# A state space branch whose last chunk of each group moves behind the next group's first tile

**Profile.** One profiled execution on the slowest core, in us unless ns is written; L12 is line 12 of the kernel. 1 busy time (PEld: TensorE's weight loads), 2 busy tenths in 40 slices (PEclk: granted clock), 3 DMA queues, 4 the chain that ended last, 5 costly groups with the idle time before them and its releaser, 6 DMA issues.

```text
span 2172.2 us, 23313 instructions
## 1 busy us (share of the span) xinstructions
PE 2007.8 (92%) x9626; PEld 1432.6 (66%) x9626; DVE 1020.2 (47%) x1596; ACT 723.2 (33%) x1156; POOL 230.4 (11%) x273
## 2 busy tenths in 40 slices
PE   7999999999999999899999998899995988888887
PEld 6777788888888888777777865578892322323322
DVE  4467434437666524577888366653344111111113
ACT  4353432335444313554455325552321100101000
POOL 2000000011000002011121041200013111111110
PEclk9999999999999999999999999999996999999999
DMA  7241222243222333133123220122229999999995
GB/s 263 88 136 59 78 78 97 97 155 127 97 97 97 126 107 128 59 130 110 67 87 110 91 93 20 59 78 97 102 77 418 413 423 423 423 423 422 417 417 215
DMA packets 56858, 380.46 MB, mean 175 GB/s; under 512 B 12936, under 2 KB 13192, under 8 KB 23856
## 3 DMA queue, kind: packets, MB, share of 16 engines
q1 hardware_dynamic: 38304, 339.23, 40.1%
q0 software_dynamic: 17872, 38.68, 5.0%
q10 hardware_dynamic: 576, 1.05, 0.2%
HBM read 378.82 MB, written 27.89 MB: 187 GB/s over the span
## 4 chain that ended last, share of the span: by engine, by line
PE 68%; DMA 16%; DVE 11%; ACT 3%; POOL 1%; issue 1%; SPq 0%; DVEq 0%; POOLq 0%; ACTq 0%
PE PS L513 18%; PE PS L514 17%; PE PS L515 17%; DMA AR<-in_wexp 15%; PE PS L1196 5%; PE PS L949 3%; PE PS L1219 1%; DVE AR L1603 1%; PE PS L910 1%; DVE rf L1238 1%; DVE AR L1485 1%; PE PS L1036 1%; PE PS L1023 1%; POOL AR L2655 1%; DVE AR L1596 0%
## 5 line engine op out<-in xcount | busy, mean ns | idle before, releaser
L513 PE MATMUL PS<-rf,rf 128*128 128x512 f32 (+1 forms) x2008 | 767.6, 382 | 9.0 <-DVE rf L1238 8.0
L514 PE MATMUL PS<-rf,rf 128*128 128x512 f32 (+1 forms) x2008 | 755.9, 376 | 0.0
L515 PE MATMUL PS<-rf,rf 128*128 128x512 f32 (+1 forms) x2008 | 755.9, 376 | 0.0
L1238 DVE TENSOR_TENSOR rf<-AR,rf 128x1024 fp32r<-128x1024 f32 (+1 forms) x224 | 285.7, 1281 | 375.2 <-ACT rf L2129 375.1
L513 PEld LDWEIGHTS PS<-rf,rf 128*128 128x128 f32 x2008 | 381.4, 190 | 85.4 <-issue 11.5
L515 PEld LDWEIGHTS PS<-rf,rf 128*128 128x128 f32 x2008 | 380.7, 190 | 69.0
L514 PEld LDWEIGHTS PS<-rf,rf 128*128 128x128 f32 x2008 | 381.2, 190 | 66.9 <-issue 1.2
L2129 ACT ACTIVATE rf<-AR 128x1024 fp32r<-128x1024 f32 (+1 forms) x224 | 243.9, 1099 | 268.5 <-PE PS L515 215.3
L1196 PE MATMUL PS<-AR 128*64 128x512 f32 x1024 | 271.6, 640 | 50.5 <-DMA AR<-in_wexp 49.2
L1196 PEld LDWEIGHTS PS<-AR 128*64 128x64 f32 x1024 | 85.5, 147 | 230.8 <-issue 157.1
L2074 DVE TENSOR_TENSOR AR<-AR,PS 128x256 f32<-128x256 f32 x32 | 13.5, 421 | 358.9 <-ACT AR L2644 358.9
(11 more groups left out here) (331 smaller groups left out, 1808.9 us busy)
## 6 DMA issues: line engine op xcount, KB each, us to landing
AR<-in_wexp SPq DMA_DIRECT2D x62, 2048.0 KB, 35.9
AR<-in_wpack SPq DMA_DIRECT2D x123, 1024.0 KB, 4.9
AR<-in_wexp SPq DMA_DIRECT2D x68, 1024.0 KB, 38.1
AR<-acud POOLq DMA_DIRECT2D x16, 512.0 KB, 4.1
AR<-ya SPq DMA_DIRECT2D x4, 1024.0 KB, 7.9
bvec<-bv POOLq DMA_DIRECT2D x1, 2560.0 KB, 15.7
AR<-in_x SPq DMA_DIRECT2D x4, 512.0 KB, 7.4
AR<-bvec POOLq DMA_DIRECT2D x8, 256.0 KB, 2.9
```

Of the source, the lines that this page charges most:

```text
L513: e.i.matmul(o, ws[0], xs[0], start=start, stop=False)
L514: e.i.matmul(o, ws[0], xs[1], start=False, stop=False)
L515: return e.i.matmul(o, ws[1], xs[0], start=False, stop=stop)
L1238: e.i.tensor_tensor(rounded(p.place + p.width, p.width), src, rounded(p.place, p.width).bitcast(F32), ALU.subtract).then_inc(*tick("w_lo", ...
```

**Old kernel.**

| what | us |
|---|---|
| time, median of 3 runs (lowest to highest) | 2173.44 (2172.63 to 2174.03) |
| the profiled execution's own time | 2173.97 |
| its span in the trace | 2172.2 |
| TensorE busy | 2007.8 (92%) |
| VectorE busy | 1020.2 (47%) |
| ScalarE busy | 723.2 (33%) |

**Computes.**

```python
def ssd_branch(z, xbc, dt_raw, conv_w, conv_b, dt_bias, a_log, d_skip, ssd_norm_g):
    ...
    xbc = jax.nn.silu(xbc)                      # after a causal convolution of width 4
    xs, bm, cm = jnp.split(xbc, [SSD_D_INNER, SSD_D_INNER + G * N], axis=-1)
    ...
    a_cum = jnp.cumsum(dt_c * a.reshape(G, J), axis=2)
    xdt = xs * dt_c[..., None].astype(xs.dtype)
    seg = a_cum[:, :, :, None] - a_cum[:, :, None, :]
    decay = jnp.exp(jnp.where(causal, seg, -jnp.inf)).astype(xs.dtype)
    cb = jnp.einsum('bclgn,bcsgn->bclsg', cm, bm)
    y_diag = jnp.einsum('bclsgj,bcsgjp->bclgjp', cb[..., None] * decay, xdt)
    decay_to_end = jnp.exp(a_cum[:, :, -1:] - a_cum).astype(xs.dtype)
    states = jnp.einsum('bclgn,bclgjp->bcgjpn', bm, xdt * decay_to_end[..., None])
    ...                                         # prev: the state carried from chunk to chunk
    y_off = jnp.einsum('bclgn,bcgjpn->bclgjp', cm, prev) * jnp.exp(a_cum)[..., None].astype(xs.dtype)
    y = (y_diag + y_off + xs * d_skip.reshape(G, J)[:, :, None].astype(xs.dtype)).reshape(b, s, SSD_D_INNER)
    yz = (y * jax.nn.silu(z)).reshape(b, s, G, SSD_D_INNER // G)
    return rms_norm(yz, ssd_norm_g.reshape(G, -1)).reshape(b, s, SSD_D_INNER)
```

**Change tried.** The last chunk's carried part, inner part and turns are issued behind the first convolution tile of the next group, and for the fourth group behind the first quarter of the q projection; VectorE's and ScalarE's shares of that chunk follow in their programs; GpSimd's program is unchanged. The part inside a chunk waits for that chunk's scaled rows (`xd`, g, c) and no longer for those of the last chunk. The additions of a chunk become a function, `chunk_rows`, with the same operations. Lines that are left out of the diff are the old bodies that the new functions repeat.

```diff
@@ -548,8 +548,8 @@
                             m.then_inc(*tick("acc", (name, i)))
                     if u < 3:
                         m.then_inc(*tick("w_read", (name, u)))
-                    if u == 1 and between:
-                        between()
+                    if between:
+                        between(u)
...
@@ -862,13 +862,38 @@
                                 k == 0, k == 7)
                 m.then_inc(*tick("acc", ("zt", g, c)))
 
+            def carried(g, c):
+
+                b, was = banks.take(("of", g, c), ("v_out", ("of", g, c)))
+                e.wait_ge(*at(*was))
+                e.wait_ge(*at("v_out", ("pv", g, c - 1)))
+                e.i.matmul(PS[:, b, :], CT[:, g, 128 * c:128 * c + 128], PV, start=True, stop=True).then_inc(
+                    *tick("acc", ("of", g, c)))
+
+            def inside(g, c):
+
+                eb = EB[:, c % 2, :]
+                b, was = banks.take(("yd", g, c), ("v_out", ("yd", g, c)))
+                e.wait_ge(*at(*was))
+                e.wait_ge(*at("v_out", ("xd", g, c)))
+                e.wait_ge(*at("v_out", ("em", g, c, 1)))
+                for h in range(8):
+                    m = e.i.matmul(PS[:, b, 64 * h:64 * h + 64], eb[:, 128 * h:128 * h + 128],
+                                   XD[:, c, 64 * h:64 * h + 64], start=True, stop=True)
+                m.then_inc(*tick("acc", ("yd", g, c)))
+
             for g in range(4):
                 for j in range(4):
                     conv_tile(f"xs{g}", j, 4 * g + j)
+                    if j == 0 and g:
+
+                        carried(g - 1, 3)
+                        inside(g - 1, 3)
+                        turn(g - 1, 2)
                     if j:
                         xs_rows(g, j - 1)
-                    if j < 2 and g:
-                        turn(g - 1, 2 + j)
+                    if j == 2 and g:
+                        turn(g - 1, 3)
...
@@ -884,38 +909,29 @@
                 m.then_inc(*tick("acc", ("cbm", g)))
                 gate_rows(g, 0)
                 xs_rows(g, 3)
-                for c in range(4):
-                    eb, tc = EB[:, c % 2, :], slice(128 * c, 128 * c + 128)
-                    if c < 3:
-                        gate_rows(g, c + 1)
+                for c in range(3):
+                    gate_rows(g, c + 1)
                     if c:
-                        b, was = banks.take(("of", g, c), ("v_out", ("of", g, c)))
...
-                    if c < 3:
-                        b, was = banks.take(("st", g, c), ("v_out", ("pv", g, c)))
-                        e.wait_ge(*at(*was))
-                        e.wait_ge(*at("a_out", ("br", g)))
-                        e.wait_ge(*at("v_out", ("xe", g, c)))
...
-                    if c in (1, 2):
+                        carried(g, c)
+                    b, was = banks.take(("st", g, c), ("v_out", ("pv", g, c)))
...
+                    e.wait_ge(*at("v_out", ("xe", g, c)))
+                    e.i.matmul(PS[:, b, :], BR[:, c, :], XE[:, c % 2, :], start=True, stop=True).then_inc(
+                        *tick("acc", ("st", g, c)))
+                    if c:
                         turn(g, c - 1)
-                    b, was = banks.take(("yd", g, c), ("v_out", ("yd", g, c)))
-                    e.wait_ge(*at(*was))
-                    e.wait_ge(*at("v_out", ("xd", g, 3)))
-                    e.wait_ge(*at("v_out", ("em", g, c, 1)))
...
-
-            def last_turned():
-                turn(3, 2)
-                turn(3, 3)
-
-            rows("q0", N3, 4, lambda i: ("a_out", ("q0", i)), last_turned)
+                    inside(g, c)
+
+            def last_chunk(u):
+                if u == 0:
+                    carried(3, 3)
+                    inside(3, 3)
+                    turn(3, 2)
+                if u == 2:
+                    turn(3, 3)
+
+            rows("q0", N3, 4, lambda i: ("a_out", ("q0", i)), last_chunk)
...
@@ -1619,17 +1635,51 @@
                     e.i.tensor_tensor(eh, eh, CB[:, 128 * c:128 * c + 128].unsqueeze(1).to_broadcast([128, 4, 128]),
                                       ALU.mult).then_inc(*tick("v_out", ("em", g, c, hh)))
 
-            todo = None
+            def chunk_rows(g, c):
+
+                t1 = T1[:, c % 2, :]
+
+                prior = (g, c - 2) if c > 1 else (g - 1, c + 2)
+                if c:
+                    e.wait_ge(*at("acc", ("of", g, c)))
+                    e.wait_ge(*at("a_out", "exa"))
+                    if prior[0] >= 0:
+                        e.wait_ge(*at("acc", ("yt",) + prior))
+                    e.i.tensor_tensor(h8(t1), h8(ps(("of", g, c))), b4(EXA, c, g), ALU.mult).then_inc(
+                        *tick("v_out", ("of", g, c)))
...
+                e.wait_ge(*at("acc", ("yd", g, c)))
+                if c:
+                    e.wait_ge(*at("v_out", ("of", g, c)))
+                    e.i.tensor_tensor(t1, t1, ps(("yd", g, c)), ALU.add).then_inc(*tick("v_out", ("yd", g, c)))
...
+                e.wait_ge(*at("p_out", ("t2", g, c)))
+                e.wait_ge(*at("v_out", ("yd", g, c)))
+                e.i.tensor_tensor(t1, t1, T2, ALU.add).then_inc(*tick("v_out", ("t1", g, c)))
+                gated(g, c)
+
             for g in range(4):
                 base = PART[f"xs{g}", 0]
                 for j in range(4):
                     lows.upto(e, base + (3, 4, 6, 7 if g < 3 else 6)[j])
                     conv_taps(f"xs{g}", j, 4 * g + j, EB[:, j % 2, 0:512])
+                    if j == 0 and g:
+                        chunk_rows(g - 1, 3)
                     if j:
                         xs_rows(g, j - 1)
-                    if j == 0 and todo:
-                        finish(*todo)
-                        todo = None
+                    if j == 1 and g:
+                        finish(g - 1, 3)
...
@@ -1645,50 +1695,21 @@
                         *tick("v_out", ("xd", g, n)))
                     if n == 0:
                         weigh(g, 0)
-                for c in range(4):
-                    if todo:
-                        finish(*todo)
-                    if c < 3:
-                        exponents(g, c + 1)
-                    t1 = T1[:, c % 2, :]
-
-                    prior = (g, c - 2) if c > 1 else (g - 1, c + 2)
+                for c in range(3):
...
-                    gated(g, c)
-                    todo = (g, c)
-                    if c < 3:
-                        weigh(g, c + 1)
+                        finish(g, c - 1)
+                    exponents(g, c + 1)
+                    chunk_rows(g, c)
+                    weigh(g, c + 1)
+                finish(g, 2)
                 if g < 3:
                     lows.upto(e, base + 9)
             lows.upto(e, PART["q0", 0] + 4)
-            finish(*todo)
-            for u in range(4):
+            chunk_rows(3, 3)
+            ahead("q0", 0)
+            ahead("q0", 1)
+            finish(3, 3)
+            for u in range(2, 4):
                 ahead("q0", u)
 
@@ -2439,20 +2463,20 @@
                 highs.upto(e, base + 8)
                 gates(g, 0)
                 exponents(g, 0)
-                for c in range(4):
-                    if c < 3:
-                        gates(g, c + 1)
-                        exponents(g, c + 1)
-                    if c in (1, 2):
+                for c in range(3):
+                    gates(g, c + 1)
+                    exponents(g, c + 1)
+                    if c:
                         turn(g, c - 1)
                     finish(g, c)
                 if g < 3:
                     highs.upto(e, base + 9)
             highs.upto(e, PART["q0", 0] + 4)
+            finish(3, 3)
+            turn(3, 2)
             for u in range(4):
                 ahead("q0", u)
-                if u == 1:
-                    turn(3, 2)
+                if u == 2:
                     turn(3, 3)
 
```

More of the change, by code:

```diff
@@ L886, in tensor @@
                 xs_rows(g, 3)
-                for c in range(4):
-                    eb, tc = EB[:, c % 2, :], slice(128 * c, 128 * c + 128)
-                    if c < 3:
-                        gate_rows(g, c + 1)
+                for c in range(3):
+                    gate_rows(g, c + 1)
                     if c:
-                        b, was = banks.take(("of", g, c), ("v_out", ("of", g, c)))
-                        e.wait_ge(*at(*was))
-                        e.wait_ge(*at("v_out", ("pv", g, c - 1)))
-                        e.i.matmul(PS[:, b, :], CT[:, g, tc], PV, start=True, stop=True).then_inc(*tick("acc", ("of", g, c)))
-                    if c < 3:
-                        b, was = banks.take(("st", g, c), ("v_out", ("pv", g, c)))
-                        e.wait_ge(*at(*was))
-                        e.wait_ge(*at("a_out", ("br", g)))
-                        e.wait_ge(*at("v_out", ("xe", g, c)))
-                        e.i.matmul(PS[:, b, :], BR[:, c, :], XE[:, c % 2, :], start=True, stop=True).then_inc(
```

(55 more changed lines are left out.)

**Outcome.** New time over old: 0.9952, so close to no change.

| what | before | after |
|---|---|---|
| time, median us, 5 runs each (lowest to highest) | 2172.9 (2172.58 to 2174.03) | 2164.41 (2158.56 to 2164.49) |
| ratio, with its 95% interval | | 0.9952 (0.9938 to 0.9967) |
| the profiled execution's own time, us | 2173.97 | 2164.41 |
| its span, us | 2172.2 | 2162.6 |
| TensorE busy, us | 2007.8 | 1998.5 |

The kernel became faster by 8.5 us, 0.48%. The last line says more than the time: over the whole execution TensorE stands still as long as before. What was won is that its work runs faster. Two windows with the same work show where. Each runs from the second turn of the first group's rows (L843) to the first product behind the projections `q0`, `q1` and `kv`; the first is of the kernel before, the second of the changed one.

The account below looks back on a forecast made before the run. TensorE was taken to bound the branch, waiting for VectorE at group ends. Up to 6.6 us in each of four groups, 26 us, less 1 to 1.5 us a group, gave 21 us: 2152.5 us, between 2146 and 2164.

Parts of the forecast that it names:

- What bounds the kernel: State space branch, four group ends: TensorE waits for VectorE's weighted decays, up to 2.3 us each, then runs at lower clock.
- That the move hides the wait: Group ends: 24 products of the next group's first convolution tile, 5.5 us, cover the 2.3 us wait; fourth group: q projection quarter.
- up to 6.6 us a group lies on the path: All four groups: the group end's cost and the first chunk's wait together could be won, four times, 26 us.
- 5.4 us at its end: Each group end: 2.3 us of wait, 1.65 and 1.4 us of slower products behind it.
- 1.2 us at its first chunk: Each group's first chunk: products wait 1.2 us for scaled rows of chunks that they don't read.
- I take off 1 to 1.5 us a group: Each group: allowance for VectorE's smaller room and last chunk's additions between first and second convolution tile; leaves 21 us.
- VectorE, late at the new place, holds TensorE up again ... and the clock falls there: Rival, each group's first tiles: waits of 2 us or more, time stays 2174 us; chance of within 0.2% 0.07.

Follow-up runs that it names:

- the move alone: The changed kernel with the wait for the last scaled rows put back, leaving only the last chunk's move; 2165.1 us, ratio 0.9960 to the kernel before.

**Why the prediction came out half right.**

The main cause of the outcome: the last chunk's waits went as planned (14.7 us of TensorE's idle time in the branch), and 13.4 us of new waits took their place, because work that TensorE needs next stood behind the moved chunk's work in the fixed order of ScalarE and VectorE. What is left of the gain, 2162.6 against 2172.2 us of span, is for the most part TensorE's work at the higher clock: its busy time fell from 2007.8 to 1998.5 us, and in the stretch of the branch, where it fell from 308.5 to 299.8 us for the same work, the granted clock rose from 0.96 to 0.98. Three of the four largest new waits, 2.9 us at the third convolution tile of each later group, came from the order of two weight halves: with these written ahead of the moved chunk's work the kernel took 2155.18 us instead of 2164.41. In the profiled executions some 2.4 us of that lay ahead of the branch, in work that both kernels share, at a granted clock of 1.00 instead of 0.94; with the fourth wait mended too the two executions were level there, and the kernel took 2152.8 us.

- *What bounds the kernel:* TensorE, held at each group end by VectorE's weighted decays, with half clock behind the wait. Right. In the kernel before, the waits of 2.3 us were there four times (9.2 us), each followed by half clock, and all of them are gone.
- *That the move hides the wait:* right. The products inside a chunk wait for nothing in the changed kernel.
- *That up to 6.6 us a group lies on the path (5.4 us at its end, 1.2 us at its first chunk), 26 us in all:* the group ends do; the 1.2 us at the first chunk does not. When each chunk waited for its own scaled rows alone and nothing was moved, the time did not fall (ratio to the kernel before 1.0008, 0.9998 to 1.0017). VectorE is busy for 26.1 of the 27.6 us from 1031.0 us to the second group's end at 1058.6 us in the kernel before, so TensorE only arrives earlier at the next wait for it. With the old wait put back into the changed kernel the ratio was 0.9960 (0.9949 to 0.9970), beside the change's 0.9952 (0.9938 to 0.9967), which is the same within the noise. Some 5 us of the sum were no gain by themselves.
- *"I take off 1 to 1.5 us a group":* this is the step that failed, by its size and its place. That allowance was for a VectorE that is late at the new place. The forecast gain was 21 us, to 2152.5, and the time came out at 2164.41, 0.4 us above the range that went up to 2164. A gain of 8.5 us leaves 17.5 of the 26 us, so that 4.4 us a group had to come off. What the trace shows at the start of each later group is 2.9 us of wait and, in one of the three, 2.8 us of half clock behind it, and there was a fourth place that the prediction did not see at all: the q projection, where the last turn comes a quarter later, the positions, angles and the sine follow it, and the four copies that free the next projection's banks stand behind the sine. That wait was 3.0 us, with half clock behind it. With the sine issued behind the copies this wait fell to 0.9 us, the half clock there went, and the kernel took 2159.07 us, in a range that overlaps the changed kernel's.
- *"VectorE, late at the new place, holds TensorE up again ... and the clock falls there":* this happened in part. The place was the third tile of each later group, and in the profiled execution the clock fell at one of the three. But it was no lack of room on VectorE: with the same work in another order, the weight halves ahead of the moved chunk's work and the sine behind the copies, the kernel took 2152.8 us (ratio 0.9901, 0.9884 to 0.9917). That this meets the forecast 2152.5 us is in part luck: the 5 us that the forecast took off were meant for VectorE, and some 5 us of its sum, the first chunks' waits, were no gain for another reason.

The Trainium skill's page "TensorE: Matmul & The Clock Gate" says in its "Architectural detail" that the queues of ScalarE and VectorE are strictly first in, first out. The trace of the changed kernel agrees: ScalarE stood idle for 2.28 us ahead of the square at 1127.00 and wrote the weight half, which needed nothing from it, at 1128.11.

What stays open: the five executions of the changed kernel lie between 2158.56 and 2164.49 us. A fall of the clock costs some 2.8 us in the profiled one, so two falls more or less would cover that. The fastest execution has the highest mean granted clock, 0.976, but among the others, at 0.971 to 0.974, time and clock do not go together; that the clock makes the spread is not shown.

**What to carry to other kernels.**

When a block of work is moved behind other work, follow every engine that has a share of it, and ask what stands behind that share in its fixed order: here two weight halves and a set of copies, none of which needed the moved block, cost 11.6 us of time (2164.41 against 2152.8 us), more than the 8.5 us that the change won. As far as this case shows, a wait that is removed is worth its length only if the engine that released it isn't itself the limit up to the next wait; compare that engine's chain from the one wait to the next before adding both. And look at the moved block's end as at its start: the last group's neighbour is another stage, with other banks and other loads.

**What the runs showed of the hardware.**

The length of a wait alone did not tell whether the clock falls behind it. Before the change each of the four waits of 2.31 us at a group end was followed by products at half the clock, and so was one of the four waits of 1.2 us. After it two of the three waits of 2.9 us at the third convolution tile were not, a wait of 3.0 us at the q projection was, and of two waits of 3.1 us there one was (the move alone) and one was not (the weight halves written first). All seven traces hold a wait of 2.07 us for a low weight half behind the projections (at 1257.71 us in the changed kernel). In three of them half clock follows (granted clock 0.72 in the 6 us from there), in four it does not (1.00). The Trainium skill's page "TensorE: Matmul & The Clock Gate", section "What's actually happening", says of a kernel's first products that the number at the lower clock varies from run to run of one kernel. This case's rows lie in the middle of a kernel and show the like: 13 such products behind one wait of 2.9 us, and none behind its two equals in the same execution.
